# The last four key pages multiplied on VectorE behind the block inversion, in a hybrid attention and DeltaNet step on eight cores

**Profile.** How to read it: one execution, slowest core, us unless ns; L and a number is a source line. 1 busy time by engine, 2 the same in 40 slices (tenths; PEclk the granted TensorE clock), 3 DMA queues, 4 the chain that set the end, 5 groups by cost and what they waited for, 6 DMA issues and landing times.

```text
span 518.7 us, 9750 instructions; the slowest of 8 cores (509.7 to 518.7 us)
## 1 busy us (share of the span) xinstructions
PE 446.8 (86%) x3595; PEld 307.5 (59%) x3595; DVE 272.5 (53%) x538; ACT 162.6 (31%) x327; POOL 150.6 (29%) x114
## 2 busy tenths in 40 slices
PE   0899899798999748990598899999949999999997
PEld 0677674577887426880466788878733344443463
DVE  1973477608787767755330178555513666641120
ACT  2940254256511143430065423112311234322010
POOL 0000100565672268887105312434502000000000
PEclk9999999989999969996696899999969999999999
DMA  7871007761132132333504130454394899902001
GB/s 173 256 203 61 23 0 174 169 213 27 18 88 91 40 110 94 121 123 121 121 4 123 28 116 1 126 155 128 127 260 144 245 345 276 303 30 65 1 3 42
DMA packets 30703, 61.61 MB, mean 119 GB/s; under 512 B 11448, under 2 KB 11840, under 8 KB 30656
## 3 DMA queue, kind: packets, MB, share of 16 engines
q1 hardware_dynamic: 26048, 44.20, 29.3%
q0 software_dynamic: 4608, 16.78, 10.1%
HBM read 58.31 MB, written 2.67 MB: 118 GB/s over the span
## 4 chain that ended last, share of the span: by engine, by line
PE 64%; DVE 12%; POOL 7%; issue 7%; DMA 5%; ACT 4%; DVEq 0%; SPq 0%; ACTq 0%; POOLq 0%
PE ps L1397 21%; PE ps L1802 9%; PE ps L1390 5%; POOL prod L534 5%; PE ps L1883 3%; PE ps L1862 3%; DVE sc L1068 2%; DVE big L912 2%; PE ps L1420 2%; DMA pages<-in_cache_v,ridx 2%; DMA big<-in_xT 2%; PE ps L1691 2%; PE ps L1548 2%; DMA wraw<-in_w_chunks 2%; PE ps L1533 2%
## 5 line engine op out<-in xcount | busy, mean ns | idle before, releaser
L501 POOL TENSOR_TENSOR sm<-sm,half 128x8 f32<-128x8 f32 (+3 forms) x18 | 23.0, 1278 | 170.6 <-DVE sm L930 75.0
L1397 PE MATMUL ps<-whi,xhi 128*128 128x512 f32 x128 | 56.8, 444 | 10.0 <-POOL wlo L366 10.0
L1397 PE MATMUL ps<-xhi,whi 128*128 128x512 f32 x128 | 54.1, 422 | 8.6 <-DVE wlo L366 8.6
L1397 PE MATMUL ps<-wlo,xhi 128*128 128x512 f32 x128 | 51.8, 405 | 0.0
L1397 PE MATMUL ps<-whi,xlo 128*128 128x512 f32 x128 | 51.6, 403 | 0.0
L1397 PE MATMUL ps<-xhi,wlo 128*128 128x512 f32 x128 | 51.1, 399 | 0.0
L1397 PE MATMUL ps<-xlo,whi 128*128 128x512 f32 x128 | 51.0, 398 | 0.0
L366 POOL TENSOR_TENSOR wlo<-wraw,whi 128x512 fp32r<-128x512 f32 x24 | 32.0, 1357 | 47.5 <-ACT whi L612 47.5
L1397 PEld LDWEIGHTS ps<-whi,xhi 128*128 128x128 f32 x128 | 25.1, 196 | 21.0 <-issue 17.4
L912 DVE SCALAR_TENSOR_TENSOR big<-vmem,cst,big 128x1024 f32<-128x1024 f32 x24 | 32.5, 1353 | 7.9 <-ACT utail L635 6.1
L1397 PEld LDWEIGHTS ps<-xhi,whi 128*128 128x128 f32 x128 | 24.9, 194 | 16.2 <-issue 11.8
(11 more groups left out here) (365 smaller groups left out, 854.6 us busy)
## 6 DMA issues: line engine op xcount, KB each, us to landing
wraw<-in_w_chunks SPq DMA_DIRECT2D x48, 256.0 KB, 3.4
wmem<-in_w_chunks SPq DMA_DIRECT2D x16, 512.0 KB, 12.2
big<-in_xT SPq DMA_DIRECT2D x8, 512.0 KB, 9.1
wraw<-in_w_chunks SPq DMA_DIRECT2D x8, 512.0 KB, 7.3
big<-in_w_out SPq DMA_DIRECT2D x8, 512.0 KB, 7.6
big<-in_w_up_b SPq DMA_DIRECT2D x4, 512.0 KB, 12.6
xmem<-in_w_up_a SPq DMA_DIRECT2D x4, 512.0 KB, 9.6
ld_dram<-big SPq DMA_DIRECT2D x32, 16.0 KB
```

Of the source, the lines that this page charges most:

```text
L501: return nc.gpsimd.tensor_tensor(dst, src, n, ALU.pow).then_inc(signalled(signal), 1)
L1397: ins = T.matmul(dst, left[u], right[v], start=first and i == 0, stop=last and i == 2, **more)
```

**Timings so far.**

| | us |
|---|---|
| median of 3 runs (522.48 to 524.47) | 524.44 |
| the profiled execution | 520.25 |
| its span, slowest core | 518.7 |
| spans of the eight cores | 509.7 to 518.7 |
| TensorE busy | 446.8 (86%) |
| VectorE busy | 272.5 (53%) |
| POOL busy | 150.6 (29%) |
| products on POOL into prod, 12 of them (L534) | 29.6, mean 2.463 |

**Task.**

```python
# the sample's attention: one query against 4096 cached keys, in 32 pages
s = jnp.einsum('nqhmd,nkhmd->nhmqk', q, k) * (A_DH ** -0.5)   # k: pages of cache_k by page_table, and the own key
p = jax.nn.softmax(jnp.where(mask, s, -jnp.inf), axis=-1)
p = p[:, :, 0] - lam * p[:, :, 1]
o = jnp.einsum('nhqk,nkhe->nqhe', p, v)
...
# the prompt's gated DeltaNet, in chunks: a unit lower triangular system per chunk and head
lmat = jnp.where(strict, jnp.einsum('...id,...jd->...ij', kb, k) * decay, 0.0)
amat = lmat + jnp.eye(CHUNK)
sol = lax.linalg.triangular_solve(amat, rhs, left_side=True, lower=True, unit_diagonal=True)
# then a scan over the chunks, which carries the state s
```

**Change tried.** Pages 12 to 15 are no longer multiplied by POOL, which only issues their gathers; VectorE multiplies them and sums them behind the inversion and the QK products, ahead of the clearing of S. Page 11 is summed between the inversion and the QK products, and pages 7 to 10 are summed at other steps of the inversion.

```diff
-SCORE_STEPS = (10, 12, 14, 15, 17, 18, 20, 21, 23, 24, 26, 28)
+LATE = 12
+SCORE_STEPS = (10, 12, 14, 17, 20, 23, 27)
...
         def score(g):
 
+            if g >= LATE:
+                if g + PAGE_RING < GATHERS:
+                    gather("cache_k", g + PAGE_RING, "page_mul", g + 1)
+                return
             po.wait_ge(s[f"page_in{g % PAGE_RING}"], 16 * (g // PAGE_RING + 1))
...
             invert(j)
 
+        scores(LATE - 1)
         dve.wait_ge(*once("qgram_ready"))
...
         V.tensor_scalar(mq, mq, 0.25, EPS, ALU.mult, ALU.add).then_inc(once("qlmean_ready")[0], 1)
+
+        for g in range(LATE, GATHERS):
+            dve.wait_ge(s[f"page_in{g % PAGE_RING}"], 16 * (g // PAGE_RING + 1))
+            dve.wait_ge(s["page_red"], g)
+            V.tensor_tensor(products(g).rearrange("p (a n) -> p a n", a=TPR), pages[:, g % PAGE_RING, :].rearrange("p (a n) -> p a n", a=TPR),
+                            each(qB[:], TPR), ALU.mult).then_inc(s["page_mul"], 1)
+            scores(g)
 
         V.memset(S, 0.0).then_inc(s["s_done"], 1)
```

**Estimate beforehand.** The prediction took TensorE's 17.76 us wait for VectorE's inversion and QK products as the bound: about 17 us gained, part given back, the lift 13.6 us earlier, half a microsecond taken off, giving 511.3 us, range 508.0 to 516.0.

**After the run.** The kernel now needs 3.4% less time.

The changed kernel takes 504.93 us (median of 4 runs, 503.19 to 509.76) against 523.46 us (4 runs, 521.91 to 524.47): a ratio of 0.9663, 95% interval 0.959 to 0.9736. Executions in which the cores of one die showed a lower clock and took longer are left out of the ratios and intervals of this document, but not of the medians. In the profiled execution the eight cores span 493.1 to 503.0 us, on average 496.8 us, where they spanned 513.7 us on average; the slowest core went from 518.7 to 503.0 us. It enters the stretch 3.25 us earlier than in the profile before (step 11 of the inversion starts at 203.17 instead of 206.42 us). The change doesn't touch what stands ahead of that moment, and over the eight cores it lies only 0.44 us earlier on average, so most of the 3.25 us is a difference between executions.

A forecast was written before the change was run, and what follows sets the result against it.

The forecast's parts named there:

- The inversion is freed: Inversion on VectorE: four reductions of 1.22 us and idle time at POOL's pace leave; last block step ends near 232 us.
- A product of 1,024 columns takes 1.2 to 1.3 us on VectorE: Pages 12 to 15 behind the inversion: twice the 0.65 us of 512 columns; 2.5 us with reduction, 10 us for four.
- Part is given back ahead of the lift: VectorE before the transpose: four pages 10 us, late gathers of pages 14 and 15 some 2 us; transpose ends near 248.5 us.
- TensorE has 10.06 us of work up to the lift and then waits about 3 us: TensorE ahead of the lift: reaches it near 245.5 us, starts it near 248.7 in place of 262.28 us.
- What follows should shift as a whole: From the lift's start on: all behind moves with the lift, 13.6 us earlier less half a microsecond, with no further change.

**Why the prediction was wrong.**

The main cause of the gain is the place of the last four key pages. Before, TensorE waited 17.76 us for VectorE's QK products, which stood behind an inversion that also had to serve those pages. With them and page 11 moved behind, and pages 7 to 10 given more steps, the inversion ends 18.86 us earlier, TensorE goes on after 0.15 us, and the lift starts 11.46 us earlier (means of eight cores). The engine is secondary: with the pages behind the inversion but multiplied by POOL, the kernel took 509.25 us; with VectorE's products inside the inversion, at the steps of the kernel before, it took 522.65 us, a ratio of 0.9982 to the kernel before, and TensorE waited 17.72 us. The changed kernel takes 504.93 us, and the kernel before took 523.46 us beside it. What the new steps of pages 7 to 11 give by themselves was not measured; at the old ones VectorE waited 8.2 us for POOL ahead of these pages in core 2.

The forecast was 511.3 us with a range of 508.0 to 516.0. Step by step:

- *The inversion is freed.* Right. It was put at about 25.6 us from the start of step 11 (232 less 206.4 us) and ended at 25.77 us; TensorE was to hardly stop, and stopped for 0.15 us.
- *A product of 1,024 columns takes 1.2 to 1.3 us on VectorE.* Right: 1.22 us, against 2.40 us on POOL. The Trainium skill, in "GPSIMD Engine Reference", section 3.1, gives a ratio of 1.96 between the two engines for an elementwise addition of 2,048 fp32 columns; for this multiplication of 1,024 columns the trace agrees, with 2.40 / 1.22 = 1.97.
- *Part is given back ahead of the lift.* The mechanism was right and its size too small. The transpose was to end 42.1 us from the start of step 11 and ended at 44.45 us, and the lift started 11.46 us earlier where 13.6 were forecast. The undersized term is the transfers: a gather was taken to need at most about 4.4 us, with half a microsecond off for crowding. Page 14's needed 6.81 us from issue to product, because it shares the DMA engines with the inverted blocks, which travel in rows of 128 bytes, and in core 2 VectorE waited 4.61 us for pages where some 2 us had been put. With the blocks held back until it had landed it took 4.33 us, and VectorE was through with the pages 2.30 us earlier. The Trainium skill says, in "DMA: Bandwidth & Descriptors", section "Issuing engines are not separate DMA queues", that transfers started by different engines run on the same 16 DMA engines and interleave; these two runs agree.
- *TensorE has 10.06 us of work up to the lift and then waits about 3 us.* Too much work and too little wait, without effect on the time, since the transpose came last: the work took 8.70 us and the wait was 7.82 us in core 2. Before, the low clock of the long wait had lasted into this work (0.85 on average); after, it ran at 1.00.
- *"What follows should shift as a whole."* This step failed, and it put the time outside the range. From its first matmul to the scan the lift, with the same instructions, became 4.97 us shorter, 27.17 for 32.14 us. Without that, the 11.46 us of the lift and the 0.44 us ahead of it would have given about 511.6 us (an estimate, from the measured 523.46 us), inside the range. In the kernel before, the granted clock fell from 1.00 to 0.50, that is from 2.4 to 1.2 GHz, 13 to 14 us after the start of the lift and stayed there for about 14 us, in all eight cores; the matmuls of the lift's third stage took 311 ns each, for 218 ns in the changed kernel. In the changed kernel the low clock lay on TensorE's new, shorter wait and the first 8 to 10 us of the lift, and not on the later stages. On the early stages it cost nothing, 16.00 for 15.95 us, as TensorE had stood idle there for 3.05 us at full clock and now for 0.77 us; the later ones took 11.17 for 16.19 us. That the clock is the cause was shown on the kernel before: with 12 useless matmuls put where TensorE paused for a weight transfer in the lift, the clock stayed at 1.00, the lift took 26.90 us, and the kernel took 519.14 us beside 524.76 us, a ratio of 0.9884.

The sign of it was in the profile before: a granted clock of 0.6 in a slice of the lift in which TensorE was busy for 8 tenths. The forecast has no term for the clock. The Trainium skill's "TensorE: Matmul & The Clock Gate", section "What's actually happening", lists the two states, 1.2 GHz for an idle engine and 2.4 GHz for a busy one. The fall in the wait agrees with it (0.60 on average in 17.7 us without a matmul); in the lift the clock fell when TensorE had been busy for 10.72 of the 13 us before, and it stayed low while TensorE was busy for 12.20 of the next 13 us. There the two differ, and the measurement counts.

What the traces show is what stood ahead of the low stretch. In the profiles of the kernel before, of the changed kernel and of six variants, 64 cores in all, there are 18 in which the clock was low for 10 us or more in the later stages of the lift; in all 18 TensorE had paused just before for 1.80 to 3.25 us for a weight transfer. In the other 46 that pause was at most 1.44 us, or absent. In the changed kernel it was 0.41 to 1.07 us: slowed by the low clock in the early stages, TensorE came to it about 2 us later, when the weights had nearly landed. That the pause matters is shown by the 12 matmuls, which filled it and took the low stretch away in all eight cores; that it decides alone is not shown.

What remains open is what decides where the clock falls first. With the kernel before's long wait filled with useless matmuls, seven of eight cores lost the long low stretch in the lift (27.21 us on average for the lift, 30.87 us in the one left), so it has to do with that wait. But the wait alone doesn't decide it: with VectorE's products inside the inversion one core had the whole wait and not the long low stretch (26.19 us), and with the changed kernel's wait filled, two of eight cores got it back (35.44 and 31.66 us). No run tells why the cores differ. As the time is that of the slowest core, one such core can hide much of the gain of the others: the first of these two filled kernels took 521.54 us for 522.42 us, no measurable gain, while in its profile the cores spanned 508.2 us on average and the core with the stretch 516.7 us.

Of the 16.9 us by which the mean span of the cores fell, then, 11.5 are the earlier lift, 5.0 the clock in the lift, and 0.4 an earlier entry that the change doesn't touch. The medians, which go by the slowest core, differ by 18.5 us, and the slowest cores of the two profiled executions by 15.7 us; the runs of the changed kernel, 503.19 to 509.76 us, spread by more than this difference.

**What to carry to other kernels.**

Work that nobody needs soon must not stand in the chain of an engine that another engine waits for: moving it behind the hand-off paid, moving it to a faster engine at the same place in the chain did not. Before you say that all behind a saving shifts as a whole, look at TensorE's granted clock in the stages behind it: here a low stretch was free where TensorE had idle time (16.00 for 15.95 us) and cost 5 us where it was busy nearly throughout (16.19 for 11.17 us), and a change of timing moved it from one to the other. Look too for a pause of TensorE just ahead of it, as filling that pause took it away. Two transfers that used to lie apart may meet when a wait goes; take the loaded time for both, not the quiet one.

**What the runs showed of the hardware that was not expected.**

- Added matmuls made a kernel faster: 12 more in a pause of the lift, about 2.8 us of work, and the stretch around them fell by 5.2 us.
- In the kernel before the clock fell to 0.50 in the lift though TensorE had matmuls in 10.72 of the 13 us ahead of it, 320 of 366 of them of 32x32; the longest pause was one of 1.93 us for a weight transfer, from 274.17 to 276.10 us, and the clock fell at 275.7 us. It stayed low while TensorE was busy for 12.20 of the next 13 us.
- The same program gives this stretch 26.16 us in one core and 30.87 us in another (the filled wait of the kernel before), with no difference in its instructions.
- A gather of 512 KB took 4.33 us from issue to use with no blocks under way and 6.81 us, in one core 8.82 us, beside 512 KB of blocks in rows of 128 bytes.
